# Scattering expert rows with an addition into the residual instead of into four planes

### What does this kernel compute?

```python
h = x + mixer(rmsnorm(x))                          # short convolution + windowed attention
m = rmsnorm(h, g_ffn)
top_v, top_i = top_k(m @ w_router + b_router, 4)   # 4 of 32 experts for each row
gate = softmax(top_v)
y[t, k] = swiglu(m[t] @ w_up[e] + b_up[e]) @ w_down[e] + b_down[e]    # e = top_i[t, k]
h = h + sum_k gate[t, k] * y[t, k]
h = h + sigmoid(rmsnorm(h, g_ple) @ w_ple_gate) * (p @ w_ple)         # "the gates"
out = rmsnorm(h, g_final)
```

### Which lines change?

1. The scatter of each block goes to `h_rows` with an addition in the DMA (`compute_op=ALU.add`); its indices are those of the gather (`rowi`), the same row of h for every expert. Within a block no row comes twice; blocks are kept apart by the wait on `scattered` that was there. The planes `y_rows`, their zeros, the table `dsti` with its two DVE instructions, the loads `yk` and the sums (`add_rows`, POOL's L812) are gone. Before the first scatter POOL waits until h is written (`h_out`).
2. g_ple is no longer multiplied into the rows but into the rows of w_ple_gate: `round_ple` and `split_ple` work in four pieces of 512 columns with a scale for each partition (`gpc`). The order of the chunks becomes (row half, column half), and `n_turn` turns `hq` itself. The 0.5 MB of `gple` and the small `gpl4` go.
3. The order in the tail: SP issues the last w_down loads ahead of `bd3` and the last w_ple_gate chunk behind the rows of tile 0; DVE takes `split_ple(3)` and ACT `round_ple(4)` later; tile 0 goes in halves (`h_half_of`, `n_turn_half`); `FILL` is 4.

```diff
-FILL = 14
+FILL = 4
...
-                    for k in range(TOPK):
-                        sp.dma_start(y_dram[KROWS * k:KROWS * k + T], A["c_zero"]).then_inc(zeroed, 16)
...
+            for l in range(DNC):
+                sp.wait_ge(tiles_done, TB + 12 * nb - 16 + l + 1)
+                sp.dma_start(raw[l][:], one(w_dn, bass.ds(e_prev, 1), l)).then_inc(landed[l], 16)
             sp.wait_ge(xh_done, nb)
...
                 sp.dma_start(hq[i][:], h_dram[rows]).then_inc(x_in[i], 16)
-                sp.dma_start(yk[i % 2][:, 0:2, :], y_parts[rows, 0:2, :]).then_inc(x_in[i], 16)
-                sp.dma_start(yk[i % 2][:, 2:4, :], y_parts[rows, 2:4, :]).then_inc(x_in[i] if i else y_in, 16)
...
             sp.wait_ge(scattered, 16 * nb - 16)
             tile_rows(0)
+            sp.wait_ge(tiles_done, TB + 12 * nb - 7)
+            sp.dma_start(gate_r[3][:], A["w_ple_chunks"][4]).then_inc(landed[8], 16)
...
-                nc.gpsimd.indirect_dma_start(y_dram, bass.IndirectOffsetOnAxis(ap=index, axis=0), yrow[0:count], None,
-                                             bounds_check=TOPK * KROWS - 1, oob_is_err=False).then_inc(scattered, 16)
+                nc.gpsimd.indirect_dma_start(h_dram, bass.IndirectOffsetOnAxis(ap=index, axis=0), yrow[0:count], None,
+                                             bounds_check=T - 1, oob_is_err=False, compute_op=ALU.add).then_inc(scattered, 16)
...
-                nc.scalar.activation(gate_h[g - 1][:], gate_r[g - 1][:], ACT.Copy).then_inc(rounded, 1)
+                for j in range(KH):
+                    cols, k = slice(512 * j, 512 * j + 512), KH * ((g - 1) // 2) + j
+                    ins = nc.scalar.activation(gate_h[g - 1][:, cols], gate_r[g - 1][:, cols], ACT.Copy, scale=gpc[:, k:k + 1])
...
-                nc.vector.tensor_tensor(gate_l[g - 1][:], gate_r[g - 1][:], gate_h[g - 1][:].bitcast(F32), ALU.subtract)\
-                  .then_inc(split_done, 1)
+                    ins = nc.vector.scalar_tensor_tensor(out=gate_l[g - 1][:, cols], in0=gate_r[g - 1][:, cols], scalar=gpc[:, k:k + 1],
+                                                         in1=gate_h[g - 1][:, cols].bitcast(F32), op0=ALU.mult, op1=ALU.subtract)
```

More of the change, by code:

```diff
@@ L686, in _ @@
                 sp.dma_start(bd3[NEXP * g:NEXP * g + NEXP].bitcast(F32), bs_dram[:, g % 2, 2 * FF:]).then_inc(bd_in, 16)
[L687 to L690, removed]
             sp.wait_ge(tiles_done, TB + 12 * nb - 11)
@@ L787, in _ @@
                 if b == 3:
-                    pool.wait_ge(zeroed, 16 * TOPK)
+                    pool.wait_ge(h_out, 16 * NST)
                 if b >= 3:
@@ L794, in _ @@
                     count = SCAP if b - 3 in SMALL else CAP
-                    rows_to(dsti[0:count, b - 3:b - 2], count)
+                    rows_to(rowi[0:count, b - 3:b - 2], count)
             with pool.Fori(PEEL, last) as i:
@@ L807, in _ @@
             pool.wait_ge(scattered, 16 * nb - 16)
-            for i in range(1, NT):
-                y = yk[i % 2] if i < NT - 1 else yk4
-                pool.wait_ge(x_in[i], 64 if i < NT - 1 else 144)
-                for k in (0, 2):
-                    nc.gpsimd.tensor_tensor(y[:, k, :], y[:, k, :], y[:, k + 1, :], ALU.add).then_inc(pair_sum, 1)
         @block.scalar
@@ L1772, in slot_table @@
                 dve.wait_ge(row_step, 6)
[L1773 to L1774 removed]
                 nc.vector.scalar_tensor_tensor(out=padi[:], in0=plain[:], scalar=-1.0, in1=padi[:], op0=ALU.add, op1=ALU.add)\
                   .then_inc(row_step, 1)
[L1777 to L1779 removed]
+                dve.wait_ge(row_step, 7)
+                nc.vector.tensor_copy(rowi[:, 0:NB], padi[:]).then_inc(row_step, 4)
                 for g in range(SETS):
@@ L1889, in _, with h_half_of @@
             split_ple(2)
-            split_ple(3)
-            added = [0]
-            def add_rows(i):
-                w = WF[i]
-                y = yk[i % 2] if i < NT - 1 else yk4
-                for k in range(0, TOPK, 1 if i == 0 else 2):
-                    if i:
-                        dve.wait_ge(pair_sum, 2 * (i - 1) + k // 2 + 1)
-                    elif k == 0:
-                        dve.wait_ge(x_in[0], 48)
-                    elif k == 2:
-                        dve.wait_ge(y_in, 16)
-                    if k:
-                        dve.wait_ge(y_add, added[0])
-                    nc.vector.tensor_tensor(hq[i][:], hq[i][:], y[:, k, 0:w], ALU.add).then_inc(y_add, 1)
-                    added[0] += 1
+            def h_half_of(hf):
+                cols = slice(512 * hf, 512 * hf + 512)
+                dve.wait_ge(x_in[0], 32)
+                dve.wait_ge(bd_mm, hf + 1)
+                nc.vector.tensor_tensor(hq[0][:, cols], ps[:, 2 * BIAS_SLOT[0] + hf, :], hq[0][:, cols], ALU.add)\
+                  .then_inc(h_add if hf else h_half, 1)
             dve.wait_ge(tiles_done, TB + 12 * nb)
@@ L2634, in n_turn, with n_turn_half @@
             def n_turn(i):
-                if i:
-                    pe.wait_ge(nrow, i + 1)
-                    pe.wait_ge(nlo, i)
-                else:
-                    pe.wait_ge(yl_done, 3)
-                    pe.wait_ge(nrow_half, 1)
-                for k in range(WF[i] // P):
-                    if i == 0 and k == 4:
-                        ins.then_inc(ntr, 1)
-                        pe.wait_ge(nrow, 1)
-                    ins = nc.tensor.transpose(slot2(2)[:, P * k:P * k + P], xnb[:, i % 3, P * k:P * k + P], ident[:])
+                pe.wait_ge(h_add, i + 1)
+                pe.wait_ge(nlo, i)
+                for k in range(WF[i] // P):
+                    ins = nc.tensor.transpose(slot2(2)[:, P * k:P * k + P], hq[i][:, P * k:P * k + P], ident[:])
+                ins.then_inc(ntr, 1)
+            def n_turn_half(hf):
+                pe.wait_ge(h_add if hf else h_half, 1)
+                for k in range(4 * hf, 4 * hf + 4):
+                    ins = nc.tensor.transpose(slot2(2)[:, P * k:P * k + P], hq[0][:, P * k:P * k + P], ident[:])
                 ins.then_inc(ntr, 1)
@@ L2669, in gates_of @@
                     pe.wait_ge(g_sig, 2 * (i - 1))
-                for g in range(4):
+                for at_g, g in enumerate((0, 2, 1, 3) if i else range(4)):
                     if i == 0:
@@ L2744 @@
     ple = [a["w_ple"][0].reshape(2, P, D).transpose(1, 0, 2).reshape(P, CH)]
-    ple += [quarter(a["w_ple_gate"][0], kh, ch) for ch in range(2) for kh in range(2)]
+    ple += [quarter(a["w_ple_gate"][0], kh, ch) for kh in range(2) for ch in range(2)]
     arrays["w_ple_chunks"] = np.ascontiguousarray(np.stack(ple))
```

111 lines of the change are left out of this document (40 added, 71 removed).

### Where does the old version spend its time?

How to read it: one execution, slowest core, us unless ns; L and a number is a source line. 1 busy time by engine, 2 the same in 40 slices (tenths; PEclk the granted TensorE clock), 3 DMA queues, 4 the chain that set the end, 5 groups by cost and what they waited for, 6 DMA issues and landing times.

```text
span 1494.2 us, 36367 instructions
## 1 busy us (share of the span) xinstructions
PE 1463.3 (98%) x15688; PEld 816.3 (55%) x15688; DVE 733.3 (49%) x1643; ACT 246.4 (16%) x449; POOL 99.4 (7%) x130
## 2 busy tenths in 40 slices
PE   9999999999999999999999999999999999999987
PEld 8999999987543334333344333344333344333575
DVE  5468333354655444543354543354543454545685
ACT  5433322224100000000000000000000000001236
POOL 0000000000000001000001000001000001000050
PEclk9999999999999999999999999999999999999999
DMA  8421922356999999999999999999999999999861
GB/s 285 146 63 52 324 87 86 110 190 246 342 375 405 413 414 413 404 410 416 415 414 415 405 407 415 414 415 412 401 410 411 413 412 411 399 408 411 342 215 47
DMA packets 57305, 492.14 MB, mean 329 GB/s; under 512 B 11079, under 2 KB 16439, under 8 KB 27300
## 3 DMA queue, kind: packets, MB, share of 16 engines
q1 hardware_dynamic: 50212, 473.59, 79.7%
q0 software_dynamic: 6928, 17.49, 3.3%
q10 hardware_dynamic: 96, 0.07, 0.0%
HBM read 478.28 MB, written 29.53 MB: 340 GB/s over the span
## 4 chain that ended last, share of the span: by engine, by line
PE 89%; DVE 4%; DMA 3%; ACT 2%; issue 1%; SPq 0%; DVEq 0%; ACTq 0%
PE ps L2494 41%; PE ps L2504 21%; PE ps L2088 11%; PE ps L2279 3%; DMA raw_pair<-w_up_pairs 3%; PE ps L2028 2%; PE ps L2030 2%; PE ps L2029 2%; PE ps L2491 2%; PE ps L2473 1%; ACT S L900 1%; DVE hq L1906 1%; DVE S L1316 1%; PE ps L2310 0%; PE ps L2659 0%
## 5 line engine op out<-in xcount | busy, mean ns | idle before, releaser
L2494 PE MATMUL ps<-raw_pair,xT 128*32 128x512 f32 x5688 | 620.6, 596 | 0.0
L2494 PEld LDWEIGHTS ps<-raw_pair,xT 128*32 128x32 f32 x5688 | 182.6, 111 | 422.3 <-issue 422.3
L2504 PE MATMUL ps<-raw_pair,acT 128*32 128x256 f32 x5760 | 316.3, 379 | 0.0
L2504 PEld LDWEIGHTS ps<-raw_pair,acT 128*32 128x32 f32 x5760 | 187.1, 110 | 135.9 <-issue 17.4
L1790 DVE TENSOR_SCALAR gl<-ps 128x256 f32<-128x256 f32 x94 | 34.2, 419 | 438.0 <-ACT gl L1094 438.0
L1832 DVE STREAM_TRANSPOSE acT<-arow 32x192 f32<-32x192 f32 (+1 forms) x512 | 187.1, 366 | 7.4
L1822 DVE STREAM_TRANSPOSE xT<-xg 32x256 f32<-32x256 f32 x372 | 161.8, 435 | 11.5 <-DMA xg<-m_rows,ius 5.8
L1094 ACT ACTIVATE gl<-ps 128x256 f32<-128x256 f32 x94 | 29.4, 384 | 651.2 <-PE ps L2494 623.9
L2088 PE MATMUL ps<-aTh,wh 128*128 128x272 f32 x512 | 107.3, 291 | 0.1
L2088 PE MATMUL ps<-aTh,wl 128*128 128x272 f32 x512 | 106.0, 289 | 0.0
L2088 PE MATMUL ps<-aTl,wh 128*128 128x272 f32 x512 | 105.7, 288 | 0.0
(11 more groups left out here) (436 smaller groups left out, 1215.0 us busy)
## 6 DMA issues: line engine op xcount, KB each, us to landing
raw_pair<-w_up_pairs SPq DMA_DIRECT2D x122, 2048.0 KB, 16.0
raw_pair<-w_down_pairs SPq DMA_DIRECT2D x60, 2048.0 KB, 17.1
raw_pair<-w_mix SPq DMA_DIRECT2D x25, 1024.0 KB, 5.2
raw_pair<-w_up_pairs SPq DMA_DIRECT2D x9, 1024.0 KB, 5.4
y_rows<-c_zero SPq DMA_DIRECT2D x4, 2176.0 KB, 21.6
raw_pair<-w_down_pairs SPq DMA_DIRECT2D x8, 1024.0 KB, 19.0
yk<-y_rows SPq DMA_DIRECT2D x8, 1024.0 KB, 8.4
raw_pair<-w_ple_chunks SPq DMA_DIRECT2D x4, 1024.0 KB, 21.9
```

What stands on the lines that cost most here:

```text
L2494: ins = mmul(ps[32 * j:32 * j + 32, b, :], xT[:, k, 32 * g:32 * g + 32], w[:, 512 * q:512 * q + 512], start=False, stop=(k == UPC - 1))
L2504: ins = mmul(ps[32 * j:32 * j + 32, bank + b, 0:LB], a, raw[slot][:, D * (k % 2) + LB * q:D * (k % 2) + LB * q + LB], start=(k == 0), stop ...
```

### How long did it take before?

| | |
|---|---|
| median of 3 runs | 1496.6 us (1496.05 to 1497.66) |
| the profiled execution | 1496.07 us, of which 1494.2 us are the span of the trace |
| busy in the span | PE 1463.3 us (98%), DVE 733.3 (49%), ACT 246.4 (16%), POOL 99.4 (7%) |
| DMA | 492.14 MB, 329 GB/s on average; HBM read 478.28 MB, written 29.53 MB |
| the chain that ended last | PE 89%, DVE 4%, DMA 3%, ACT 2% |

### Faster or slower?

The kernel now needs 0.77% more time.

The changed kernel takes 1509.35 us (median of five runs, 1504.33 to 1510.53) against 1496.6: ratio 1.0077, 95% interval 1.0062 to 1.0091. It is 12.8 us slower, which is clear of the noise. The profiled execution took 1508.48 us, its span is 1506.5 us. The forecast was 1512.

What follows compares the result with a forecast made beforehand. TensorE was taken to bound the loop, with DMA engines also full and 5.7 us in reserve. 16.2 us in the blocks less 0.8 in the tail, +15.4 on 1496.07, gave 1511.5, forecast as 1512 us; range 1488 to 1533.

Steps and rivals of the forecast that it cites:

- The reserve: Expert blocks: weight loads could land 5.7 us later at the loop's end before TensorE waits; added DMA work eats this.
- The price: Scatters in the blocks: DMA time per megabyte the addition reads, taken as 2.82 us; chance of 2.4 to 3, 48%.
- the 1491 us: Rival for the blocks: the addition costs the DMA engines nothing, only the tail counts; 1491 us, chance 26%.
- Price from the trend (5.3): Rival for the blocks: 5.3 us a megabyte, from the trend of landing times; 1531 us, chance 12%.
- 16.2 us in the blocks: Blocks: 19.3 us of added DMA time, 5.7 into the reserve, 13.6 of waits, plus 2.6 earlier: +16.2 us.
- The 2.6 us ahead of 590 us: First blocks, where the reserve is nil: four scatters, 0.9 MB of additions, cost 2.6 us.
- Where it shows: Signs in blocks: TensorE waits some 16 us from about 1050 us; landings climb to 26 or 27; q0 share 1.5 times.
- Nothing in front, nothing for `dsti` and `h_out`: Ahead of the blocks: dropping zeros and `dsti`, and POOL's wait for `h_out`, were each put at nothing.
- The tail: After the last down product: gates start at 1422.7, 0.8 us earlier, if the reserve is used up.
- The late chunk: Tail: with the reserve used up, the last w_ple_gate chunk lands 4.5 us later, at 1407.6.
- With the reserve left: Tail, if weights land as before: gates start at 1418.1, 5.3 us earlier.
- The clock: Tail: TensorE's clock may add or take up to 2 us, with fewer idle products and less waiting.

Runs made afterwards that it cites:

- e2: Changed kernel, but the scatter writes its rows over those of h_rows instead of adding; 1491.8 us, ratio 0.9967.
- e4: Changed kernel with the planes, zeros, sums and plain scatter back, tile 0 summed in column halves; 1503.6 us, ratio 1.0046.
- e7: As e4, but the planes of tiles 1 to 3 are summed by twelve DMAs with addition, 10 idle products; 1515.6 us.
- e8: As e4, but DVE sums tile 1 between its splits, POOL's sums come behind them, 10 idle products; 1502.1 us.
- e9: As e2, with 14 instead of 4 idle products in the tail; 1489.5 us, ratio 0.9948.
- e5: Kernel before, without addition, each block's rows scattered a second time into a tensor nobody reads; 1515.4 us, ratio 1.0117.
- e1: Kernel before with one edit: the scatter adds into the four zeroed planes instead of writing them; 1514.3 us, ratio 1.0125.
- e3: Changed kernel, last w_down pair of each block in the loop loaded 512 columns short, 0.26 MB less a block; 1493.9 us.

### Why was the prediction right, point by point?

- **The reserve.** Right. The account from the table: the three kernels that add have blocks of 980.3 us and landings of 27.2 on average, the five with planes or without addition that differ from before (e2, e4, e7, e8, e9) 968.6 and 20.5. The reserve that was eaten is 6.6 us (put at 5.7), and the wait 11.7. Some 1.4 of the 11.7 lie in the first five intervals, where the traces differ by chance as well; counting only what the later blocks have over 31.99 us, the three average 9.6.
- **The price.** The term of the sum that was mis-sized. Lost and eaten together are 18.3 us. The prediction had 19.3 + 2.6 = 21.9 at 2.82 us a megabyte. The whole scatter moves 8.57 MB, some 0.7 of them in the last two blocks; 18.3 by 7.9 are 2.3 us; with 9.6 in place of 11.7 it is 2.1, and by the share of q0 2.5. The value of a plain load, 2.44, lies among them and was the better choice. The Trainium skill, Collectives: The Full Stack, section "The bandwidth ceiling: the fold count and why AG ≠ RS ≠ AR", puts the cost of an adding transfer down to its second source read; an addition at about the price of one more transfer of its rows agrees with that. The Trainium skill, DMA: Bandwidth & Descriptors, section "Where 436 GB/s comes from", names the ports of SBUF as the bottleneck. Read as in the prediction, so that only what enters SBUF counts, it doesn't hold here: the 1491 us came out only where the addition was left out (1491.8), and `e5`'s copies out of SBUF, which would be free too, cost 17 to 19 us (1515.4 against 1496.6, and against 1498.1 beside it).
- **Price from the trend (5.3).** Wrong by a factor of two: the trend of the landing times holds more than the scatters.
- **16.2 us in the blocks.** Too much, by the price. Measured 8.2 against the profiled execution of before, whose blocks were 2.7 us longer than the average of those five, and 11.7 against that average. The 2.6 us ahead of 590 us can't be seen in the block lengths: the first five intervals sum to 149.3 us after and 149.9 before, and to 146.3 to 148.5 in the five.
- **Where it shows.** Waits from about 1050 us on: from 1006. Landings at 26 to 27 us that stay: right, though they climb by 0.4 us a block from 600 to 800 and by 0.5 from 800 to 1100, not by 0.5 or more throughout. Some 16 us of TensorE's waits from 1050 us on: 8.7 by the block lengths, 4.3 in the list of waits. Share of q0 1.5 times: 1.42.
- **Nothing in front, nothing for `dsti` and `h_out`.** Right, as far as the spread of the start lets it be seen. One row was misread on the way: slice five of the earlier trace rows isn't idle but nine tenths busy, since the zeros run in it; it is the slices behind it that are nearly idle.
- **The tail.** The late chunk: put 0.4 us ahead of the last down product's end, found 0.3 ahead (1419.9 and 1420.2). `yl` ready 7.8 us behind it: 8.1. `yl` to the gates 6.9: 7.6. Gates 14.7 us behind the down product: 15.7. With the reserve left 10.1: e2 has 10.5. Idle on TensorE up to the gates of tile 1 2.9: 2.8. The same rest: 70.6 and 70.7. No idle over a microsecond after the gates of tile 1: wrong as written, since TensorE waits 3.9 us for ACT's `sqj` at the end; but it does so in the kernel before as well.
- **The clock.** Put at up to 2 us either way, it was worth more: 4.4 us between e2 and e9 from the gates to the end.
- **The sum.** By the prediction's own steps the addition cost 16.2 + 4.6 (gates at 1422.7 instead of 1418.1) = 20.8 and the rest brought 5.3. Measured 17.5 to 17.7 and 4.8 to 5.0. The price made the total 3 us too high, and the rest brought up to half a microsecond less than put. That 1512 came so near to 1509.4 is in part luck, since differences of 2 to 4 us between single executions, in the start of the blocks, in their first intervals and in the clock of the tail, were in no term.

### What carries over to other kernels?

Where the DMA engines and TensorE are both full, ask how much later a load may land before anyone waits, and set every added megabyte against that; here some 6 us were free and 10 to 12 were not. An addition in a DMA has to be counted as one more copy of its rows. Sums that are moved out of a short tail into a full loop can cost more than the tail wins: here 17.5 us for 5.

### What did the runs show of the hardware?

- By the share of its queue a scatter with addition costs the DMA engines as much as the scatter and a second one of the same rows (21.7 and 21.9 us more for 8.57 MB in e1 and e5). By the block lengths the addition is the cheaper one (981.1 and 984.7 us). POOL needs 1.45 us to issue it instead of 0.95, and it lands after 10.6 instead of 9.4 us (changed kernel and before, 600 to 1396 us).
- An addition by DMA from HBM into SBUF, in pieces of 0.5 MB, took 5.8 us a megabyte and landed after 5.7 us (e7).
- Four of DVE's three-operand instructions of 512 columns took 6.98 us beside POOL's sums (e4) and 2.74 without (changed kernel).
- After the short idle times of the tail TensorE ran at 1.2 GHz in e2 (mean granted clock 0.61 from 1416 to 1424 us) and at 2.4 GHz in e3 (1.00 in the same window), with the same instructions there.
